# Matmul order inside a projection unit: the two passes that share a stationary block, one after the other or block by block

## Chip, core and metric

The kernel runs on one core of one Trainium2 chip. The metric is the device time of one launch in microseconds (us). TensorE (PE in the profile) does the matmuls and their weight loads (PEld), VectorE is DVE, ScalarE is ACT, GpSimd is POOL, and SyncE is SP, which issues most of the loads from memory.

## What is computed

Two layers of a mixer network over 640 tokens: one tile of 128 context tokens and four tiles of latent tokens, with 1024 features. In each layer the normalised and modulated input `h` goes through one wide input projection, four token mixers (short convolution, grouped-query attention, retention, differential attention) and gated projections that are merged, and then through an output projection:

```python
z = h @ p["w_in"]                                  # 1024 x 3840, split into 16 parts
...                                                # four mixers give y_a .. y_d
gates = jax.nn.sigmoid(h @ p["w_mgate"])           # 1024 x 4096
for i, y in enumerate(branches):                   # y times silu of its own gate path
    term = gates[..., i * D_MODEL:(i + 1) * D_MODEL] * (y @ p["w_branch"][i])
    merged = term if merged is None else merged + term
out = merged @ p["w_out"]                          # 1024 x 1024
x = x + gate * out
```

All of it is float32. The products `h @ w_in`, `h @ w_mgate` and `merged @ w_out` are what the change touches.

## The kernel before

**Three products for one.** A float32 product is made of three products of the reduced type fp32r. Each operand is split into a high part (rounded) and a low part (the rest): `h_hi`, `h_lo` for the input (later the merged activations take the same two buffers), `w_hi`, `w_lo` for the weights. The sum is hi times hi, lo times hi, and hi times lo; lo times lo is left out.

**Chunks.** Weights come in chunks of 1024 x 256 (78 of them, 70 of which feed the units below). A chunk's raw values are loaded by SP (L641) into one of two buffers. ACT rounds them into `w_hi` (L833). The low part is a subtraction, the first half (blocks 0 to 3 of the depth) by DVE (L1035) and the second half (blocks 4 to 7) by POOL (L665). `w_hi` and `w_lo` have two slots, so chunk n is split while chunk n-1 is multiplied, and only when chunk n-2 has been used.

**Units.** A unit is one output tile of a chunk, accumulated in one bank of PSUM (`G0` or `G1` in turn) over 24 matmuls: three passes of eight blocks of 128 along the depth (index `kt`). There are two kinds. A token unit (`ztok`, `out`; matmul at L1339) has a block of `h` as its stationary operand and 256 columns of the weight chunk as the moving one; there are five per chunk, one for each tile of tokens. A feature unit (`zfeat`, `gate`; matmul at L1341) has a block of the weight chunk as stationary operand and 320 columns of `h` (half of the tokens) as the moving one; there are four per chunk. There are 120 token units (24 chunks, 12 in each layer) and 184 feature units (46 chunks).

**The plan.** One list of steps gives every engine its order. A unit stands in it as three entries: `pass` with q=0, `pass` with q=1, and the unit itself, which is the third pass and ends by signalling `big_done`. Small steps of attention and retention (`turn`, `map`, `pt`, `pv` and so on) are spread between these entries, so that TensorE has a pass to do while DVE and ACT work on a softmax. At the start of each layer the chunks for the keys (`dk`) and queries (`dq`) are interleaved unit by unit, since the tiles of `h` only become ready there one after the other (`hturn` is the transposition of one such tile); the chunks `bkv` and `bq` are interleaved in the same way. The split of the next chunk stands some passes after the first of the current one, one pass in these pairs and four elsewhere.

**Waits of a pass.** Each of the three passes waits for its tile of `h` (both parts) and for `w_hi` of its chunk. Only the third pass (i = 2) waits for `w_lo`: `lo_done` from DVE and `lo_pool` from POOL. In a token unit the order is (h_hi, w_hi), (h_lo, w_hi), (h_hi, w_lo), written as (stationary, moving); in a feature unit it is (w_hi, h_hi), (w_hi, h_lo), (w_lo, h_hi).

**Other matmuls that are named below.** The scores of grouped-query attention (`map`, L1419 and L1420) are four matmuls of 320 columns in a row, all with one and the same stationary block `q_stack[:, s.qs % 2, s.h, :]` and with four different moving ranges of `k_stack`:

```python
for out, keys in outs:      # two halves of the 640 keys
    mm(out, q_stack[:, s.qs % 2, s.h, :], k_stack[:, 2 * (s.h // 2) + 1, keys], start=True, stop=False)
    ins = mm(out, q_stack[:, s.qs % 2, s.h, :], k_stack[:, 2 * (s.h // 2), keys], start=False, stop=True)
```

Of the kernel before, what the change touches and what calls it, by code (L numbers as in the profile page):

```python
# [22 lines left out]
KT = DM // P  # L23
# [444 lines left out]
def build(nc, t_in, t_out, x_mid):  # L468
    plan = make_plan()
    ctx = ExitStack()  # L470
    with ctx:  # L471
        def sb(name, shape, dt=F32):
            return ctx.enter_context(nc.sbuf_tensor(name, shape, dt))
# [8 lines left out]
        h_hi = sb("h_hi", [P, KT, TOK], F32R)  # L482
        h_lo = sb("h_lo", [P, KT, TOK], F32R)
        w_raw = sb("w_raw", [P, RAW, WK, CW])
        w_hi = sb("w_hi", [P, 2, WK, CW], F32R)
        w_lo = sb("w_lo", [P, 2, WK, CW], F32R)
# [805 lines left out]
        def _(pe):  # L1292
# [13 lines left out]
            for s in plan:  # L1306
                k = s.kind
                if k in ("pass", "ztok", "zfeat", "gate", "out"):
                    i = s.q if k == "pass" else 2
                    if k == "pass":  # L1310
                        s = s.of
                        k = "main"
                    if i == 0 and s.bank_free:
                        pe.wait_ge(big_evac if s.bank_free[0] == "act" else out_evac, s.bank_free[1])
                    if s.kind == "ztok" and s.dest in ("dk", "dq"):
                        pe.wait_ge(hl_done, NT * s.l + s.t + 1)
                    elif s.kind == "out":
                        pe.wait_ge(ml_done, NT * s.l + s.t + 1)
                    else:
                        pe.wait_ge(hl_done, NT * (s.l + 1))  # L1320
                    w = s.n % 2
                    pe.wait_ge(hi_done, s.pieces)
                    token = s.kind in ("ztok", "out")
                    g = G[s.bank]
                    if token:
                        t = slice(s.t * P, (s.t + 1) * P)
                        order = [(h_hi, w_hi), (h_lo, w_hi), (h_hi, w_lo)]
                    else:
                        half = slice(s.half * HALF, (s.half + 1) * HALF)
                        c = slice(s.blk * P, (s.blk + 1) * P)  # L1330
                        order = [(w_hi, h_hi), (w_hi, h_lo), (w_lo, h_hi)]
                    a, b = order[i]
                    if i == 2:
                        pe.wait_ge(lo_done, s.n + 1)
                        pe.wait_ge(lo_pool, s.lows)
                    for kt in range(KT):
                        first, last = i == 0 and kt == 0, i == 2 and kt == KT - 1
                        if token:
                            ins = mm(g[:, 0:CW], a[:, kt, t], b[:, w, kt, :], start=first, stop=last)  # L1339
                        else:  # L1340
                            ins = mm(g[:, 0:HALF], a[:, w, kt, c], b[:, kt, half], start=first, stop=last)  # L1341
                    if i == 2:
                        ins.then_inc(big_done, 1)
# [191 lines left out]
```

## Time and profile before

| | |
|---|---|
| time, median of 3 runs | 1627.73 us (1622.11 to 1628.13) |
| span of the profiled execution | 1622.5 us |
| PE busy | 1477.6 us, 91% |
| PEld busy | 1431.3 us, 88% |
| DVE busy | 814.6 us, 50% |
| ACT busy | 591.7 us, 36% |
| POOL busy | 364.5 us, 22% |
| granted TensorE clock, mean | 0.974 of full |
| moved from and to memory | 76 GB/s |

The profile is of one execution. Its span runs from the first to the last instruction; the other times are of whole executions and lie from 0.4 us below to 5.6 us above it. PE and PEld overlap: a weight load runs while the matmul before it streams, and a run of matmuls on the same line is drawn as one piece with its count. The duration of a single matmul includes its fill and drain, so what a matmul costs in a row of them is the distance from its start to the start of the next, and that is read as the distance between the starts of two pieces, divided by the count of the first.

### The profile page before, as it was taken

What the parts mean: (1) busy time and instruction counts of PE and PEld (TensorE: products, weight loads), DVE (VectorE), ACT (ScalarE), POOL (GpSimd) and SP (SyncE); (2) the same over time, 40 slices, a digit from 0 to 9 for tenths busy, and PEclk for the clock granted to TensorE, in tenths of its full rate; (3) what the DMA queues carried; (4) which work ended last, traced back from release to release, by engine and by line L of the source; (5) the groups of instructions that cost most, each with busy time, mean ns of one, the idle gap of its engine ahead of it and who ended that gap; (6) DMA issues with size and microseconds to landing.
All of it is one profiled execution on the core that took longest, in us unless ns stands there. A gap on an engine that the chain in (4) does not pass through costs nothing. (4 is left out here: it accounts for less than half of the span.)

```text
span 1622.5 us, 27685 instructions
## 1 busy us (share of the span) xinstructions
PE 1477.6 (91%) x10773; PEld 1431.3 (88%) x10773; DVE 814.6 (50%) x1429; ACT 591.7 (36%) x1098; POOL 364.5 (22%) x225
## 2 busy tenths in 40 slices
PE   4898788898899999999999987899989999999996
PEld 2798778898899999999999887899988999999996
DVE  3563665546444266565554465554643423654354
ACT  5455344323443333232233543342244433222221
POOL 5211012123101332343122111112310123223111
PEclk9999999899999999999999998899999999999998
DMA  9311211122100432343232111101220134213211
GB/s 315 100 56 53 65 33 45 41 66 65 59 27 30 142 116 85 117 157 104 79 111 89 62 45 54 33 27 53 73 65 27 30 119 139 66 34 130 79 40 65
DMA packets 113077, 125.64 MB, mean 77 GB/s; under 512 B 3804, under 2 KB 108856, under 8 KB 112952
## 3 DMA queue, kind: packets, MB, share of 16 engines
q1 hardware_dynamic: 106904, 107.15, 21.0%
q0 software_dynamic: 4640, 15.73, 2.6%
q8 instruction: 91, 1.49, 0.4%
q10 hardware_dynamic: 1408, 0.99, 0.2%
q14 instruction: 34, 0.28, 0.1%
HBM read 117.57 MB, written 6.29 MB: 76 GB/s over the span
## 5 line engine op out<-in xcount | busy, mean ns | idle before, releaser
L665 POOL TENSOR_TENSOR w_lo<-w_raw,w_hi 128x1024 fp32r<-128x1024 f32 (+1 forms) x106 | 238.6, 2262 | 949.3 <-ACT w_hi L833 949.3
L1341 PE MATMUL G<-h_lo,w_hi 128*128 128x320 f32 x1472 | 256.9, 318 | 0.0
L1341 PE MATMUL G<-h_hi,w_hi 128*128 128x320 f32 x1472 | 253.8, 315 | 2.6 <-ACT tg L898 2.6
L1341 PE MATMUL G<-h_hi,w_lo 128*128 128x320 f32 x1472 | 255.4, 317 | 0.0
L1341 PEld LDWEIGHTS G<-h_lo,w_hi 128*128 128x128 f32 x1472 | 230.1, 194 | 0.9
L1341 PEld LDWEIGHTS G<-h_hi,w_hi 128*128 128x128 f32 x1472 | 226.9, 192 | 3.3 <-ACT tg L898 2.9
L1341 PEld LDWEIGHTS G<-h_hi,w_lo 128*128 128x128 f32 x1472 | 229.3, 194 | 0.3
L833 ACT ACTIVATE w_hi<-w_raw 128x1024 fp32r<-128x1024 f32 (+1 forms) x180 | 164.5, 974 | 61.9 <-PE G L1339 48.7
L939 ACT ACTIVATE work<-S,neg_max 128x640 f32<-128x640 f32 (+1 forms) x120 | 84.9, 708 | 231.9 <-DVE neg_max L1167 214.7
L902 ACT ACTIVATE tg<-G 128x320 f32<-128x320 f32 x128 | 55.7, 435 | 280.9 <-PE G L1341 278.0
L1035 DVE TENSOR_TENSOR w_lo<-w_raw,w_hi 128x1024 fp32r<-128x1024 f32 x74 | 113.3, 1532 | 78.5 <-ACT w_hi L833 78.5
L1339 PE MATMUL G<-w_hi,h_hi 128*128 128x256 f32 x960 | 136.1, 284 | 7.1 <-issue 5.2
L1339 PE MATMUL G<-w_hi,h_lo 128*128 128x256 f32 x960 | 135.2, 284 | 0.0
L1339 PE MATMUL G<-w_lo,h_hi 128*128 128x256 f32 x960 | 134.8, 283 | 0.2 <-POOL w_lo L665 0.2
L1339 PEld LDWEIGHTS G<-w_hi,h_hi 128*128 128x128 f32 x960 | 123.5, 192 | 8.2 <-issue 5.5
L1339 PEld LDWEIGHTS G<-w_lo,h_hi 128*128 128x128 f32 x960 | 123.8, 192 | 0.4 <-issue 0.4
L1339 PEld LDWEIGHTS G<-w_hi,h_lo 128*128 128x128 f32 x960 | 123.7, 192 | 0.3
L1099 DVE SCALAR_TENSOR_TENSOR tg<-tg,BK 128x320 f32<-128x320 f32 x96 | 46.6, 486 | 149.8 <-PE BK L1355 138.8
L1167 DVE TENSOR_REDUCE neg_max<-S 128x1 f32<-128x640 f32 x96 | 78.7, 819 | 17.7 <-PE S L1417 9.2
L1438 PE MATMUL TO<-zv,work 128*128 128x64 f32 x672 | 85.3, 271 | 1.4 <-DVE o_s L1187 1.3
L1438 PEld LDWEIGHTS TO<-zv,work 128*128 128x128 f32 x672 | 83.1, 193 | 2.4 <-DVE o_s L1187 1.8
L1417 PE MATMUL S<-k_stack,q_stack 128*128 128x320 f32 (+1 forms) x144 | 40.6, 365 | 41.5 <-ACT work L939 41.3
(219 smaller groups left out, 1936.4 us busy)
## 6 DMA issues: line engine op xcount, KB each, us to landing
w_raw<-in_w_mgate SPq DMA_DIRECT2D x32, 1024.0 KB, 5.6
w_raw<-in_w_in SPq DMA_DIRECT2D x30, 1024.0 KB, 5.4
w_raw<-in_w_ada SPq DMA_DIRECT2D x20, 1024.0 KB, 5.4
w_raw<-in_w_branch SPq DMA_DIRECT2D x32, 256.0 KB, 6.0
w_raw<-in_w_out SPq DMA_DIRECT2D x8, 1024.0 KB, 5.0
merged<-in_w_ada SPq DMA_DIRECT2D x4, 1024.0 KB, 11.0
work<-in_x_sample POOLq DMA_DIRECT2D x4, 512.0 KB, 7.1
za<-in_x_prompt POOLq DMA_DIRECT2D x2, 512.0 KB, 4.2
```

Of the source, the lines that this page charges most:

```text
L665: pool.tensor_tensor(w_lo[:, s.n % 2, a:b, :], raw, w_hi[:, s.n % 2, a:b, :].bitcast(F32), ALU.subtract).then_inc(lo_pool, 1)
L833: nc.scalar.activation(w_hi[:, s.n % 2, a:b, :], raw, ACT.Copy).then_inc(hi_done, 1)
L902: nc.scalar.activation(tg[:, s.tg % 2, :], g[:, 0:HALF], ACT.Tanh, scale=0.5).then_inc(big_evac, 1)
L939: nc.scalar.activation(dst, src, ACT.Exp, bias=neg_max[:, col:col + 1], accum_out=e_sum[:, col:col + 1]).then_inc(exp_done, 1)
L1035: V.tensor_tensor(w_lo[:, s.n % 2, a:b, :], raw_slot(s.slot)[:, a:b, :], w_hi[:, s.n % 2, a:b, :].bitcast(F32), ALU.subtract).then_inc(lo_ ...
L1099: V.scalar_tensor_tensor(out=t_, in0=t_, scalar=1.0, in1=BK[:, 0:HALF], op0=ALU.add, op1=ALU.mult).then_inc(bk_evac, 1)
L1167: V.tensor_reduce(neg_max[:, col:col + 1], S[:, :].rearrange("p (a n) -> p a n", a=2)[:, :, 0:HALF], AX.XY, ALU.max, negate=True).then_inc ...
L1339: ins = mm(g[:, 0:CW], a[:, kt, t], b[:, w, kt, :], start=first, stop=last)
L1341: ins = mm(g[:, 0:HALF], a[:, w, kt, c], b[:, kt, half], start=first, stop=last)
L1417: ins = mm(out, q_stack[:, s.qs % 2, (2 * s.h + comp) % 4, :], k_stack[:, 2 * s.h + comp, keys], start=True, stop=True)
L1438: ins = mm(TO[:, 0:64], p_slot(s.head)[:, i * P:(i + 1) * P], zv[:, vt, v], start=i == 0, stop=i == len(tiles) - 1)
```

## The change

In `order` of the token unit the last two products change places, and the loop over one pass becomes a list `todo`. The first pass of a unit now holds blocks 0 to 3 of the first two products, the second pass blocks 4 to 7 of both, and within a pass the two products of a block follow each other. The third pass stays one product over eight blocks. The two products that are paired have the same stationary block: for a token unit (h_hi, w_hi) and (h_hi, w_lo), for a feature unit (w_hi, h_hi) and (w_hi, h_lo). The wait for `w_lo` moves from the third pass of a token unit to its first; in a feature unit it stays at the third. The number of matmuls, the counts of each pass, the places of all other steps and the other engines' programs are as before.

```diff
                     if token:
                         t = slice(s.t * P, (s.t + 1) * P)
-                        order = [(h_hi, w_hi), (h_lo, w_hi), (h_hi, w_lo)]
+                        order = [(h_hi, w_hi), (h_hi, w_lo), (h_lo, w_hi)]
                     else:
                         half = slice(s.half * HALF, (s.half + 1) * HALF)
                         c = slice(s.blk * P, (s.blk + 1) * P)
                         order = [(w_hi, h_hi), (w_hi, h_lo), (w_lo, h_hi)]
-                    a, b = order[i]
-                    if i == 2:
+                    if i == (0 if token else 2):
                         pe.wait_ge(lo_done, s.n + 1)
                         pe.wait_ge(lo_pool, s.lows)
-                    for kt in range(KT):
-                        first, last = i == 0 and kt == 0, i == 2 and kt == KT - 1
+
+                    if i == 2:
+                        todo = [(kt, *order[2]) for kt in range(KT)]
+                    else:
+                        todo = [(kt, a, b) for kt in range(4 * i, 4 * i + 4) for a, b in order[:2]]
+                    for m, (kt, a, b) in enumerate(todo):
+                        first, last = i == 0 and m == 0, i == 2 and m == KT - 1
                         if token:
                             ins = mm(g[:, 0:CW], a[:, kt, t], b[:, w, kt, :], start=first, stop=last)
```

## Rows read from the trace of the kernel before

**Rows 1.** The page: busy us (share of the span) and instructions of each engine.

```profile
PE 1477.6 (91%) x10773; PEld 1431.3 (88%) x10773; DVE 814.6 (50%) x1429; ACT 591.7 (36%) x1098; POOL 364.5 (22%) x225
```

**Rows 2.** Groups by shape on PE: count, busy us, mean ns, idle before.

```profile
L1341 PE MATMUL G<-h_hi,w_hi 128*128 128x320 f32 x1472 | 253.8, 315 | 2.6 <-ACT tg L898 2.6
L1339 PE MATMUL G<-w_hi,h_hi 128*128 128x256 f32 x960 | 136.1, 284 | 7.1 <-issue 5.2 <-ACT za L891 0.9 <-DVE ra L1279 0.7
```

**Rows 3.** Waits of PE: us in total, times, longest.

```profile
PE S L1417 <- ACT work L939: 41.3, 25, 5.7
...
PE G L1339 <- POOL w_lo L665: 0.2, 1, 0.2
```

**Rows 4.** PE in order of time (start, us), token unit, then feature unit.

```profile
105.43 1.12 PE L1339 MATMUL G<-w_hi,h_hi 128*128 128x256 f32 x8
...
108.31 1.34 PE L1341 MATMUL G<-h_hi,w_hi 128*128 128x320 f32 x8
109.48 1.34 PE L1341 MATMUL G<-h_lo,w_hi 128*128 128x320 f32 x8
```

**Rows 5.** PE in order of time: transposes and what follows them.

```profile
474.71 0.71 PE L1429 MATMUL TP<-cst,work 128*128 128x128 f32 x5
475.26 1.23 PE L1438 MATMUL TO<-zv,work 128*128 128x64 f32 x10
```

**Rows 6.** PE: second of four score matmuls on one block, and their follower.

```profile
433.39 0.31 PE L1420 MATMUL S<-k_stack,q_stack 128*128 128x320 f32 x1
...
433.83 1.33 PE L1341 MATMUL G<-h_lo,w_hi 128*128 128x320 f32 x8
```

**Rows 7.** PEld: weight loads of the same score matmuls, second and third.

```profile
433.24 0.19 PEld L1420 LDWEIGHTS S<-k_stack,q_stack 128*128 128x128 f32 x1
433.39 0.19 PEld L1419 LDWEIGHTS S<-k_stack,q_stack 128*128 128x128 f32 x1
```

**Rows 8.** All engines, start of layer 1: first token unit of chunk dq.

```profile
851.50 1.12 PE L1339 MATMUL G<-w_lo,h_hi 128*128 128x256 f32 x8
...
853.32 2.48 POOL L665 TENSOR_TENSOR w_lo<-w_raw,w_hi 128x1024 fp32r<-128x1024 f32 x1 [0.52 <-ACT w_hi L833]
...
853.55 1.22 PE L1339 MATMUL G<-w_hi,h_hi 128*128 128x256 f32 x8 [0.92 <-ACT za L891]
...
855.94 1.19 PE L1339 MATMUL G<-w_lo,h_hi 128*128 128x256 f32 x8 [0.22 <-POOL w_lo L665]
```

**Rows 9.** Low parts of three token chunks, layer 0: dk, dq, bq.

```profile
53.67 1.22 DVE L1035 TENSOR_TENSOR w_lo<-w_raw,w_hi 128x1024 fp32r<-128x1024 f32 x1
...
64.21 2.67 POOL L665 TENSOR_TENSOR w_lo<-w_raw,w_hi 128x1024 fp32r<-128x1024 f32 x1 [10.93 <-ACT w_hi L833]
...
347.34 2.50 POOL L665 TENSOR_TENSOR w_lo<-w_raw,w_hi 128x1024 fp32r<-128x1024 f32 x1 [9.71 <-ACT w_hi L833]
```

**Rows 10.** PE: the first pass of the first unit of each of them.

```profile
59.67 0.51 PE L1339 MATMUL G<-w_hi,h_hi 128*128 128x256 f32 x2 [0.30 <-DVE h_lo L1080]
...
67.31 1.12 PE L1339 MATMUL G<-w_hi,h_hi 128*128 128x256 f32 x8
...
350.95 0.52 PE L1339 MATMUL G<-w_hi,h_hi 128*128 128x256 f32 x3
```

**Rows 11.** Stretches: span, then busy us of PE, PEld, DVE, ACT, POOL, granted clock, DMA share, GB/s.

```profile
870.00:900.00 30.00, 30.00 (x245) 30.00 (x244) 12.79 (x20) 8.35 (x16) 5.53 (x3) 1.00 0.25 75
829.00:839.00 10.00, 6.89 (x59) 6.72 (x58) 6.51 (x13) 4.18 (x8) 4.72 (x5) 1.00 0.58 205
```

**Rows 12.** PE in order of time, behind a long and a shorter idle time.

```profile
1007.10 0.90 PE L1417 MATMUL S<-k_stack,q_stack 128*128 128x320 f32 x2 [5.67 <-ACT work L939]
1007.80 2.33 PE L1341 MATMUL G<-h_lo,w_hi 128*128 128x320 f32 x8
...
1011.90 0.71 PE L1429 MATMUL TP<-cst,work 128*128 128x128 f32 x5
...
835.54 1.69 PE L1396 MATMUL TP<-merged,za 128*128 128x128 f32 x13 [3.11 <-DVE merged L1066]
```

## The prediction, made before the changed kernel ran

> **What bounds the kernel now.** I read the page first. PE is busy 91% of the span and its weight loads 88%, DVE half of it [rows 1]. The groups by shape say where: one of three groups of 1472 feature matmuls takes 253.8 us, one of three groups of 960 token matmuls 136.1 us [rows 2]; the other two of each kind are alike, so the passes that the change rearranges, 7296 matmuls, are some 1170 of the 1478 busy us. The waits of PE come next: what it waits for is softmax and transposition work of ACT and DVE, 41.3 us in the largest of these waits; for a low part of the weights in a unit it waits once, 0.2 us [rows 3]. So the bound is TensorE's own stream, and what counts is what paces one matmul: its weight load or its moving columns.
>
> The timeline in order of time answers that, by distances between starts. A token unit, 24 matmuls of 256 columns, takes 108.31 - 105.43 = 2.88 us, 120 ns each; eight feature matmuls (320 columns) take 109.48 - 108.31 = 1.17 us, 147 ns each [rows 4]. The 64 columns between the two cost 27 ns, 0.42 ns a column, which is one column per cycle of 2.4 GHz; 256 columns are then 107 ns and 320 columns 133 ns, and 13 ns are left over for each matmul of either kind. A weight load has the same 128 x 128 block in both kinds. If it set the pace, both would have one step. What a load needs when little is streamed is seen at the transposes: 475.26 - 474.71 = 0.55 us for five, 110 ns each [rows 5]. That is under both 120 and 147 ns. The load is hidden behind the stream, with 10 ns to spare in token units and 37 ns in feature units.
>
> **The change part by part.**
>
> *The two products of a block as neighbours.* Nothing is taken away in the code: as many matmuls, each with its own operands. The kernel already has neighbours with one stationary block, the four score matmuls of grouped-query attention, 320 columns wide as in a feature unit. Their loads are all there, 0.19 us each, the second and third matmul of a group like any other [rows 7]. And the step isn't shorter: from the second matmul to the one behind the group it is 433.83 - 433.39 = 0.44 us for three, 147 ns each [rows 6], against 146 to 147 ns in feature units, where the stationary block is new each time [rows 4]. I therefore take 0 for this part. Its bounds: 2432 matmuls (1472 + 960) become the second of a pair. The rows are rounded to 0.01 us, so the step with a shared block is 143 to 150 ns over three, and against 146.5 ns each of the 2432 could gain 3.5 ns, -8.5 us in all, or lose as much, +8.5 us. I take half of that, 4 us, as the low end of the range and a quarter, 2 us, as the high one, since three steps of one group would have to err by the whole of their rounding.
>
> Here a rule of the Trainium skill speaks for a gain. "TensorE: Matmul & The Clock Gate", in the section on the steps of a matmul, says that the load is an instruction of its own so that weights can be loaded once and used by many matmuls, and "Perfetto Trace Analysis", on the most contended engine, takes the busy share of weight loads as a measure of how near TensorE is to its limit. By these, a third fewer loads would matter in a kernel with 88% load time. The rows disagree twice: neighbours on one block still load twice here [rows 7], and the load fits under the stream.
>
> *The half passes.* Each pass still has eight matmuls, so whatever stands between the passes finds the same cover as before (8 x 120 ns or 1.17 us), and the third pass still ends the unit and frees the bank. PSUM accumulates in another order; the three passes of a token unit, with three different products, average the same 120 ns that eight matmuls of 1.17 us give for their width [rows 4]. Cost 0.
>
> *The wait for the low part in feature units* stays at the third pass: 0.
>
> *The wait in token units* moves two passes ahead, by 16 x 120 ns = 1.92 us. Behind it on PE's queue stands everything of the unit, then the next transposition or unit, and so all later work. It can only bind at the first unit of a chunk, 24 times. I compared the end of the low part (DVE's or POOL's subtraction, whichever is later) with the start of the first pass. In 18 chunks it is ready early, the closest of them 59.67 - (53.67 + 1.22) = 4.78 us before. Five are tighter. The tightest ends at 64.21 + 2.67 = 66.88, 0.43 us before PE's 67.31; the loosest at 347.34 + 2.50 = 349.84, 1.11 us before 350.95 [rows 9, 10]; the three others lie between or are equal to it. At the one place where PE does wait for POOL, it starts 0.14 us after POOL's end (855.80 and 855.94) [rows 8]. All five margins are above that, so they hide the wait: 0. If that cover is gone, each costs up to 1.92 us.
>
> The sixth is the first unit of chunk dq in layer 1. Its first pass starts at 853.55, held by work of ACT, when POOL has just begun; the third starts at 855.94, after a short wait for POOL [rows 8]. After the change the first pass starts where the third does now, at 855.94, and PE stands idle from the end of the pass before (851.50 + 1.12 = 852.62) until then, 3.3 us. The unit then takes 24 steps without the 0.4 us that it now loses at the third pass (853.55 + 1.92 = 855.47 against 855.94). Its third pass starts at 855.94 + 1.92 = 857.86 instead of 855.94, and the transposition behind it as much later. So +1.9 us. The late part itself doesn't move: ACT splits the chunk behind its work on a tile of `h`, in an order that the change leaves alone.
>
> Does anything give the 1.9 us back? From 870 to 900 us PE has no gap [rows 11], and the later gaps end with ACT or DVE work that itself starts from PE's results, so the delay is handed on. The split of chunk dv is released by PE's own progress and moves along with it. I take it whole; if another delay covers it, it is 0.
>
> *The clock.* PE idle for 3.3 us could lower the granted clock. After 5.67 us idle it fell: 16 matmuls of 320 columns took 1011.90 - 1007.80 = 4.10 us, a step of 256 ns, against 16 x 0.147 = 2.35 us [rows 12]; 1.2 GHz, the lower of its two levels, would give 320 columns 267 ns, so the engine ran at it. After 3.11 us idle [rows 12] the granted clock stayed at 1.00, 2.4 GHz [rows 11]. 3.3 us is near the second. I take 0, with +1.8 us (4.10 - 2.35) as the other end.
>
> **The sum.** 0 + 0 + 0 + 1.9 + 0 = +1.9 us. Against the profiled execution that is 1622.5 + 1.9 = 1624.4 us; the median of the runs lies 5.2 us above its span, so the forecast is 1627.7 + 1.9 = 1629.6 us. That is no change by what a measurement can tell (0.5%, 8.1 us).
>
> **The rivals.**
>
> *The doubled load goes away, and with it what it costs.* If neighbours on one block needed no second load, or if the 13 ns left over in each step are the price of changing weights, 2432 matmuls lose 13 ns each: -32 us, 1596 us. For it: the overhead is there in both kinds of unit, and nothing else in the rows explains it. Against it: the score matmuls load each time and keep their step of 147 ns [rows 6, 7]. Chance 0.04.
>
> *A part of that gain.* The whole 3.5 ns of the bound: 1627.7 - 8.5 + 1.9 = 1621 us, still within 0.5%. It lies in the forecast's range.
>
> *The low parts come too late at all six tight chunks* (the other side). POOL works through its queue in order, and DVE and ACT stand ahead of it. If its subtraction ended 1.1 us later against PE than in this execution, each of the six would stall PE by up to 1.92 us, and with a clock drop at each (1.8 us) the sum is 6 x (1.92 + 1.8) = 22 us; without drops 11.5 us, 1639 us. It decides from 0.3 us at the tightest (0.43 - 0.14) to 1 us at the loosest. For it: all five margins are below half the length of one POOL subtraction [rows 9]. Against it: what POOL waits for is paced by PE's own progress, so both move together, and PE waits for a low part only once in the whole span [rows 3]. Chance 0.07.
>
> *The change doesn't do what it says*: sharing a block as neighbours takes nothing off TensorE, which is the forecast itself.
>
> **How the numbers follow.** Forecast (within 0.5%) 0.88, gain of over 0.5% 0.05 (the first rival and 0.01 for the tail of the second), loss of over 0.5% 0.07. The range is the forecast's own and holds 0.8 or more: low end, the lowest run 1622.1 + 1.9 - 4 = 1620; high end, the highest run 1628.1 + 1.9 + 2 + 1.8 = 1634.
>
> **What the changed profile would show.** Loads and matmuls still 10773 each, with pieces of count one in turn for the two products of a pair; a step of 120 ns in token units and 147 ns in feature units, in the first two passes as in the third. Near 853 us one idle time of some 3.3 us on PE ended by POOL's low part, with a granted clock of 1.00 behind it; no such wait at the other five. Everything before 853 us at the same times as now, and everything behind it 1.9 us later. The prediction is wrong if the step in the first two passes is shorter than in the third, or if waits for the low part add up to more than 4 us.

## The result: 0.44% slower, and where the time went

| | before | after |
|---|---|---|
| time, median (10 runs each) | 1626.71 us (1622.11 to 1629.69) | 1633.41 us (1630.55 to 1635.42) |
| span of the profiled execution | 1622.5 us | 1631.6 us |
| mean granted TensorE clock in it | 0.974 | 0.970 |

The ratio is 1.0044, with an interval of 1.0033 to 1.0055: slower by 6.7 us in the medians, clear of the noise, and within the 0.5% that was called no change. Which execution of before was profiled is not on record. In all runs that list both, the time of an execution is 1.7 to 1.9 us above its span, so by an estimate it took about 1624.3 us, 2.4 below the median. The one of after stands at its median. So the two traces lie 9.1 us apart where the medians lie 6.7.

The page of after, its busy times and two of its groups (line, engine, shape, count, busy us, mean ns, idle before); they answer to [rows 1, 2]:

```profile
PE 1483.8 (91%) x10773; PEld 1438.0 (88%) x10773; DVE 815.6 (50%) x1429; ACT 592.2 (36%) x1098; POOL 365.3 (22%) x225
...
L1345 PE MATMUL G<-h_lo,w_hi 128*128 128x320 f32 x1472 | 446.8, 316 | 0.0
...
L1343 PE MATMUL G<-w_lo,h_hi 128*128 128x256 f32 x960 | 237.2, 284 | 0.0
```

No matmul and no load is gone: 10773 of each, as before. The groups of the paired products show nearly twice the busy time of [rows 2] (446.8 against 253.8 us), but that is how they are drawn: each matmul now overlaps neighbours of the other group, and the union of single ones is longer than that of a run. The mean of one, 316 and 284 ns, is what it was.

The timeline of PE in after, the end of the first feature unit's second pass, its third pass and the start of the next unit (start us, duration):

```profile
109.60 0.31 PE L1345 MATMUL G<-h_lo,w_hi 128*128 128x320 f32 x1
109.74 0.31 PE L1345 MATMUL G<-h_hi,w_hi 128*128 128x320 f32 x1
109.89 0.31 PE L1345 MATMUL G<-h_lo,w_hi 128*128 128x320 f32 x1
110.04 1.34 PE L1345 MATMUL G<-h_hi,w_lo 128*128 128x320 f32 x8
111.21 0.31 PE L1345 MATMUL G<-h_hi,w_hi 128*128 128x320 f32 x1
```

Paired neighbours start 0.14 to 0.15 us apart, and the unpaired third pass takes 1.17 us for eight, 146 ns each, as in [rows 4]. Pairing changed nothing in the step.

The wait of PE for the low part in after (us in total, times, longest), which answers to [rows 3]:

```profile
PE G L1343 <- POOL w_lo L665: 3.2, 1, 3.2
```

One wait has grown, from 0.2 to 3.2 us, and it occurs once. This is the place, PE in order of time, in after; it answers to [rows 8]:

```profile
854.04 1.12 PE L1343 MATMUL G<-w_hi,h_lo 128*128 128x256 f32 x8
858.41 0.55 PE L1343 MATMUL G<-w_hi,h_hi 128*128 128x256 f32 x1 [3.25 <-POOL w_lo L665]
...
859.40 0.41 PE L1343 MATMUL G<-w_hi,h_hi 128*128 128x256 f32 x1
859.61 0.41 PE L1343 MATMUL G<-w_lo,h_hi 128*128 128x256 f32 x1
...
861.96 1.91 PE L1343 MATMUL G<-w_hi,h_lo 128*128 128x256 f32 x8
863.67 2.04 PE L1400 MATMUL TP<-merged,work 128*128 128x128 f32 x16
...
865.67 0.28 PE L1343 MATMUL G<-w_lo,h_hi 128*128 128x256 f32 x1
865.79 0.28 PE L1343 MATMUL G<-w_hi,h_hi 128*128 128x256 f32 x1
```

and the stretch around it (span, then busy us of PE, PEld, DVE, ACT, POOL, granted clock, DMA share, GB/s):

```profile
855.00:865.00 10.00, 6.75 (x38) 6.62 (x37) 3.34 (x2) 1.67 (x4) 3.28 (x3) 0.66 0.50 173
```

PE stands idle for 3.25 us and then runs at 1.2 GHz: a step of 213 ns (859.40 to 859.61) instead of 120, eight matmuls in 863.67 - 861.96 = 1.71 us instead of 0.96. At 865.67 us the step is 120 ns again.

To split the 9.1 us between the two traces I took the same instruction in each: the transposition of tile 2 in layer 1, the first matmul of chunk dv, and that of chunk bkv in layer 1. In before:

```profile
844.93 1.95 PE L1396 MATMUL TP<-merged,zv 128*128 128x128 f32 x16
...
880.69 1.12 PE L1339 MATMUL G<-w_hi,h_hi 128*128 128x256 f32 x8
...
1131.42 1.20 PE L1339 MATMUL G<-w_hi,h_hi 128*128 128x256 f32 x8
```

In after:

```profile
847.46 1.73 PE L1400 MATMUL TP<-merged,zv 128*128 128x128 f32 x14
...
887.49 0.28 PE L1343 MATMUL G<-w_hi,h_hi 128*128 128x256 f32 x1
...
1140.44 0.36 PE L1343 MATMUL G<-w_hi,h_hi 128*128 128x256 f32 x1
```

The lag is 2.5 us at the first, 6.8 us at the second and 9.0 us at the third, and 9.1 at the end. So 2.5 us had been lost before the moved wait could act, 4.3 us around the wait, and 2.2 us in the attention of layer 1 behind it. The first 2.5 us are the clock alone, and 1.5 of them arise at one place (the same matmuls lie 1.0 us apart at 580 us and 2.5 at 600 us). At 586 us PE waits 1.83 us for a scaled tile of the retention's keys, and behind this wait it runs at half clock in after and not in before; the stretch in before, then in after, and PE behind the wait in after:

```profile
580.00:592.00 12.00, 10.17 (x74) 9.38 (x74) 7.21 (x9) 2.28 (x5) 5.89 (x4) 1.00 0.65 208
```

```profile
580.00:592.00 12.00, 10.17 (x64) 9.94 (x63) 7.66 (x7) 3.01 (x6) 6.90 (x5) 0.86 0.65 208
...
586.39 1.08 PE L1455 MATMUL TO<-zv,work 128*128 128x64 f32 x8 [1.83 <-DVE work L1217]
...
589.45 1.95 PE L1345 MATMUL G<-h_hi,w_lo 128*128 128x320 f32 x8
591.23 0.31 PE L1345 MATMUL G<-h_hi,w_hi 128*128 128x320 f32 x1
```

Eight matmuls in 1.78 us instead of 1.17. The same stretch in e7 below, which has the old order and differs from before in one wait at a later place:

```profile
580.00:592.00 12.00, 10.17 (x63) 9.68 (x62) 6.98 (x8) 2.12 (x5) 5.73 (x4) 0.86 0.65 208
```

It has lost the clock there too, and so has every other trace of the runs below; the one of before is the exception. So this part belongs to the difference between single executions and not to the change.

Of the 2.2 us behind, 1.5 arise at one place as well, a wait of 1.61 us for DVE in the attention (946.7 us in before, 953.5 us in after). In before the granted clock stays at 1.00 around it (943 to 958 us), in after it is 0.89 (950 to 965 us), and the lag grows from 6.8 to 8.3 us. The clock also fell there in e4 and e6 below, which have no idle time at dq of that length, so it can't be tied to the moved wait.

### The profile page after: what moved, and what is told of

It is laid out like the page before. It is cut to its first block and busy times, and to the rows that moved or that the text cites. A ratio compares the mean times of both kernels' runs of the same rounds, so it can differ in the third digit from the quotient of the medians.

```text
span 1631.6 us, 27685 instructions
## 1 busy us (share of the span) xinstructions
PE 1483.8 (91%) x10773; PEld 1438.0 (88%) x10773; DVE 815.6 (50%) x1429; ACT 592.2 (36%) x1098; POOL 365.3 (22%) x225
## 5 line engine op out<-in xcount | busy, mean ns | idle before, releaser
L1345 PE MATMUL G<-h_hi,w_hi 128*128 128x320 f32 x1472 | 453.2, 320 | 2.6 <-ACT tg L898 2.6
L1345 PE MATMUL G<-h_lo,w_hi 128*128 128x320 f32 x1472 | 446.8, 316 | 0.0
L1345 PEld LDWEIGHTS G<-h_hi,w_hi 128*128 128x128 f32 x1472 | 285.5, 194 | 4.2 <-ACT tg L898 2.9
L1345 PEld LDWEIGHTS G<-h_lo,w_hi 128*128 128x128 f32 x1472 | 285.9, 194 | 0.0
L1345 PE MATMUL G<-h_hi,w_lo 128*128 128x320 f32 x1472 | 258.8, 320 | 0.0
L1343 PE MATMUL G<-w_hi,h_hi 128*128 128x256 f32 x960 | 239.4, 286 | 9.4 <-issue 5.2
L1343 PE MATMUL G<-w_lo,h_hi 128*128 128x256 f32 x960 | 237.2, 284 | 0.0
L1345 PEld LDWEIGHTS G<-h_hi,w_lo 128*128 128x128 f32 x1472 | 233.1, 197 | 0.2
L1343 PEld LDWEIGHTS G<-w_hi,h_hi 128*128 128x128 f32 x960 | 185.1, 193 | 10.8 <-issue 9.0
L1343 PEld LDWEIGHTS G<-w_lo,h_hi 128*128 128x128 f32 x960 | 185.3, 193 | 0.0
```

## The experiments

Two theories stood at the start of the experiments. **W**: only the moved wait costs, by its idle time and by the clock that falls behind it. **P**: the pairing itself costs, by way of the clock, since 4.8 of the 6.7 us are more than the wait's own 1.9. "Before" in the table is the median of executions of the kernel before that were taken along with the run, on the same chip. The ratio is estimated from all executions and need not be the quotient of the two medians.

| run | what | median us | before us | ratio and interval |
|---|---|---|---|---|
| after | the change | 1633.41 | 1626.71 | 1.0044, 1.0033 to 1.0055 |
| e1_wait_only | wait moved, no pairing | 1633.75 | 1627.37 | 1.0041, 1.0029 to 1.0053 |
| e2_pair_feature | feature units paired | 1626.77 | 1627.37 | 0.9995, 0.9985 to 1.0006 |
| e3_first_unit_old | paired, first token units old | 1627.62 | 1627.37 | 1.0002, 0.9990 to 1.0013 |
| e4_early_split | the change, dq split early | 1622.81 | 1627.37 | 0.9981, 0.9972 to 0.9990 |
| e5_before_early_split | before, dq split early | 1626.00 | 1626.52 | 0.9997, 0.9986 to 1.0008 |
| e6_busy_delay | before, 2.4 us of work at dq | 1627.51 | 1626.52 | 1.0011, 0.9998 to 1.0024 |
| e7_wait_dq_only | wait moved in one unit | 1634.20 | 1626.52 | 1.0055, 1.0037 to 1.0073 |
| e10_filled_wait | the change, wait filled with work | 1631.17 | 1626.94 | 1.0026, 1.0015 to 1.0037 |
| e11_early_again | as e4 | 1624.60 | 1626.94 | 0.9985, 0.9976 to 0.9993 |
| e12_before_early_again | as e5 | 1627.44 | 1626.94 | 0.9997, 0.9984 to 1.0009 |
| e8_same_block | one block for a whole unit | 1626.00 | 1626.94 | one run |
| e9_split_columns | two halves per token matmul | 2001.85 | 1626.52 | one run |

### Wait and pairing apart

e1_wait_only, against the kernel before:

```diff
-                    if i == 2:
+                    if i == (0 if token else 2):
                         pe.wait_ge(lo_done, s.n + 1)
```

> Only the wait moves: token units wait for the low part of the weights at their first pass, all matmuls stay in the old order. Theory W (the loss is the moved wait: 1.9 us of idle time at the first unit of chunk dq in layer 1, and the clock that drops behind it, 2.2 us in the changed kernel's trace, and whatever the shifted work adds): 4 to 7 us slower than before, one PE wait for POOL's w_lo of about 3.2 us near 856 us, granted clock under 1 behind it. Theory P (the pairing of products itself costs, through the granted clock or the step): at most 2 us slower than before, no more than 1.9 for the idle time.

e2_pair_feature, against the changed kernel:

```diff
-                        order = [(h_hi, w_hi), (h_hi, w_lo), (h_lo, w_hi)]
+                        order = [(h_hi, w_hi), (h_lo, w_hi), (h_hi, w_lo)]
...
-                    if i == (0 if token else 2):
+                    if i == 2:
...
-                    if i == 2:
-                        todo = [(kt, *order[2]) for kt in range(KT)]
+                    if i == 2 or token:
+                        todo = [(kt, *order[i]) for kt in range(KT)]
```

> Only the pairing, and only in the 184 feature units, where no wait moves; token units are as before. Theory W: no change against before within 1.5 us, steps of 147 ns in all three passes, mean granted clock as before. Theory P: 2 us or more slower, with more time at half clock. The rival that neighbours on one block save the second load: 1472 x 13 ns = 19 us faster.

The wait alone brings 6.4 us, the whole loss. Pairing the 184 feature units, 1472 of the 2432 pairs, brings nothing (-0.6 us, an interval around 1). P falls. The rival that the second load of a pair goes away, and 13 ns with it, falls as well: 19 us would have shown.

e3_first_unit_old, against the changed kernel:

```diff
                         order = [(h_hi, w_hi), (h_hi, w_lo), (h_lo, w_hi)]
+                        if s.t == 0:
+                            order = [(h_hi, w_hi), (h_lo, w_hi), (h_hi, w_lo)]
...
-                    if i == (0 if token else 2):
+                    if i == (0 if token and s.t > 0 else 2):
...
-                    if i == 2:
-                        todo = [(kt, *order[2]) for kt in range(KT)]
+                    if i == 2 or (token and s.t == 0):
+                        todo = [(kt, *order[i]) for kt in range(KT)]
```

> The change, except that the first unit of every token chunk keeps the old order and waits for the low part at its third pass. All other units are paired, 2112 or so of the 2432 pairs. Theory W: as before within 1.5 us, the 3.2 us wait for POOL near 856 us is gone and only the 0.9 us and 0.2 us of before are left. Theory P: 3 to 5 us slower than before, since nearly all pairs are still there.

Nearly all pairs in token and feature units, and no loss (+0.3 us). PE at the first unit of dq in this kernel shows the two short waits of [rows 8] again:

```profile
858.25 1.22 PE L1345 MATMUL G<-w_hi,h_hi 128*128 128x256 f32 x8 [0.92 <-ACT za L891]
859.30 1.12 PE L1345 MATMUL G<-w_hi,h_lo 128*128 128x256 f32 x8
860.64 1.19 PE L1345 MATMUL G<-w_lo,h_hi 128*128 128x256 f32 x8 [0.22 <-POOL w_lo L665]
```

e7_wait_dq_only, against the kernel before:

```diff
-                    if i == 2:
+                    if i == (0 if (s.kind, s.l, s.dest, s.t) == ("ztok", 1, "dq", 0) else 2):
                         pe.wait_ge(lo_done, s.n + 1)
```

> The wait moves to the first pass in one unit only, the first of chunk dq in layer 1; no pairing, all other 23 token chunks wait as before. W with one place: the whole loss, 5.5 to 7 us slower than before, as with the wait moved everywhere. If the other five tight chunks add stalls that the one profiled execution doesn't show: 2 to 4 us slower.

One wait in one unit out of 304 gives the whole loss, 7.7 us (the interval, 6.0 to 11.9 us, holds the 6.7). The five other tight chunks have no part in it.

### What the wait costs beyond its 1.9 us

e6_busy_delay, against the kernel before, and e10_filled_wait, the same lines (`if i == 0 and ...`) in the changed kernel, ahead of its wait for the low part:

```diff
+                    if i == 0 and (s.kind, s.l, s.dest, s.t) == ("ztok", 1, "dq", 0):
+                        for x in range(20):
+                            mm(g[:, 0:CW], h_hi[:, x % KT, t], w_hi[:, w, x % KT, :], start=True, stop=True)
                     for kt in range(KT):
```

> The kernel before with 20 more matmuls of 256 columns (2.4 us, into a bank that the next matmul clears) in front of the first unit of chunk dq in layer 1: the third pass comes 1.9 us later than before, as in the change, but TensorE works in that time instead of standing idle. If the idle time costs more than its length because the clock falls behind it (W), this costs only its length: 1.5 to 3 us slower than before. If any delay at this place costs 6 us, since it only shifts the later work against the clock's changes, it is 5 to 7 us slower.

> The whole change, with 20 more matmuls of 256 columns (2.4 us, cleared by what follows) ahead of the one wait for POOL at the first unit of chunk dq in layer 1, so that TensorE's idle time there falls from 3.2 us to about 0.9 and 0.5 us while the delay of the work stays. If the excess over 1.9 us is the clock that falls behind the idle time: 1.5 to 3 us slower than before, no half clock within 10 us behind the wait. If it comes from the pairing or from the delay itself: 5.5 to 7 us slower, as the change.

PE around the added matmuls in e6, then the stretch with its clock:

```profile
853.37 1.12 PE L1342 MATMUL G<-w_lo,h_hi 128*128 128x256 f32 x8
855.41 2.66 PE L1338 MATMUL G<-w_hi,h_hi 128*128 128x256 f32 x20 [0.93 <-ACT za L891]
857.90 1.12 PE L1342 MATMUL G<-w_hi,h_hi 128*128 128x256 f32 x8
...
852.00:862.00 10.00, 9.07 (x76) 8.87 (x75) 4.86 (x4) 4.01 (x8) 4.11 (x4) 1.00 0.44 147
```

The work behind is as late as in the change, but PE is idle for 0.93 us instead of 3.25, and the delay costs 1.0 us in the medians (-0.3 to 3.9 by the interval), which its length of 1.9 us fits and a loss of 6.7 doesn't (the means of its executions and of before lie 1.9 us apart). In e10, with every pair and the moved wait, 4.2 us (2.4 to 6.0) are left of 6.7; both expectations miss this, it lies between them. In its profiled execution the clock stayed at 1.00 at the place:

```profile
858.04 2.66 PE L1334 MATMUL G<-w_hi,h_hi 128*128 128x256 f32 x20 [0.93 <-ACT za L891]
...
855.00:865.00 10.00, 9.07 (x77) 8.86 (x76) 4.67 (x4) 3.65 (x7) 4.11 (x4) 1.00 0.48 160
```

The profiled executions of e1 and e7, with 3.26 us of idle time like the change's, kept full clock there. This is the stretch of e7:

```profile
853.00:863.00 10.00, 6.74 (x58) 6.57 (x57) 4.31 (x6) 3.29 (x8) 4.05 (x4) 1.00 0.49 171
```

Both are the fastest of their runs (1630.83 and 1628.90 us), and the others of the same kernels are 1.8 to 11.6 us slower. All but one of the others also have a lower mean clock than the profiled one of their kernel (in e7 0.962 to 0.970 against 0.973), which fits a fall, there or elsewhere; no trace of them shows where. So the same idle time is followed by a fall of the clock in the trace of after and by none in these two. Where it fell, in the trace of after, the stretch from tile 2's transposition to chunk dv grew by 4.3 us. The idle time accounts for 1.9 of it, which leaves 2.4 us for the fall.

The traces also show a loss that arises elsewhere. e6 and e7 have the same delay at dq, worked through in one and idle in the other, and both keep full clock there. This is the same wait of PE in each at two later places, first in e6, then in e7:

```profile
1045.51 0.56 PE L1420 MATMUL S<-k_stack,q_stack 128*128 128x320 f32 x2 [1.94 <-ACT work L939]
...
1231.91 0.76 PE L1432 MATMUL TP<-cst,work 128*128 128x128 f32 x5 [1.28 <-ACT q_stack L923]
```

```profile
1044.93 0.90 PE L1417 MATMUL S<-k_stack,q_stack 128*128 128x320 f32 x2 [1.93 <-ACT work L939]
...
1234.77 0.77 PE L1429 MATMUL TP<-cst,work 128*128 128x128 f32 x5 [1.28 <-ACT q_stack L923]
```

e7 is 0.6 us ahead at the first and 2.9 us behind at the second, so it loses 3.4 us in between; e1 loses 3.3 us on e10 in the same stretch. The granted clock from 1040 to 1060 us is 1.00 in e6 and e10 and 0.83 in e7 and e1. But it is 0.83 in e3 as well, which has no such idle time:

```profile
1040.00:1060.00 20.00, 17.21 (x107) 16.68 (x106) 10.16 (x19) 5.83 (x14) 3.23 (x3) 0.83 0.21 67
```

So falls of the clock in the attention of layer 1 differ between traces by some 3 us of time, and no trace ties them to the idle time.

The mean granted clock of every execution is on record, and it says more than one trace. In the mean it was 0.9719 in the 77 executions of before taken with these runs, 0.9691 in after, 0.9688 in e1 and 0.9682 in e7. So the kernels with the idle time spend more time at half clock: for after, 0.0028 x 1627 / 0.5 = 9.1 us more. What that costs is an estimate. In the trace of after, 3.4 us at half clock near 586 us (0.88 over 14 us) cost 1.5 us, in a stretch where PE is hardly idle. By this price the 9.1 us cost 4.0 us, and with the 1.9 us of idle time that is nearly the whole 6.3 us between the means (1633.36 and 1627.08 us). Between executions of one kernel, whose falls lie at all sorts of places, 0.001 of clock goes with only 0.75 us, which makes it 2.1 us.

The two delays filled with work agree with W only in part. In e6 the mean clock is 0.9736, no lower than before's 0.9727 on its chip. In e10 it is 0.9700 against 0.9717, lower although the wait is filled.

### The stall taken away at its cause

e4_early_split and e11_early_again, against the changed kernel; e5 and e12 have the same lines in the kernel before:

```diff
     assert not later and not due
+    at = [i for i, s in enumerate(out) if s.kind == "split" and (s.l, s.src, s.col) == (1, "w_in", D_Q)][0]
+    dq = out.pop(at)
+    to = [i for i, s in enumerate(out) if s.kind == "hturn" and (s.l, s.t) == (1, 2)][0]
+    out.insert(to, dq)
     return number(out)
```

> The whole change, with the split of chunk dq of layer 1 moved ahead of the transposition of tile 2, so that its parts are ready when the first unit asks for them. Every pair is there, the idle time is taken away at its cause. Theory W: the waits at 853 us (0.9 and 0.2 us before, 3.2 us after the change) are gone, 1 us faster to 1 us slower than before. Theory P: 3 to 5 us slower than before.

> The kernel before, old order and old wait, with the split of chunk dq of layer 1 moved ahead of the transposition of tile 2. If only idle time counts (theory W) and the pairing is worth nothing, it comes out as the changed kernel with the same move did: 3 to 5 us faster than before, with a granted clock of 0.975 to 0.977. If the pairing had brought part of that gain, it is only 1 to 2 us faster (the 0.9 and 0.2 us of waiting).

> Pairing and early split of chunk dq, again, now on the same chip as the kernel without pairing (next run). If the pairing is worth nothing, the two agree within 2 us of each other, both 1 to 4 us faster than before.

> Early split of chunk dq without pairing, beside the one with pairing. If the pairing is worth nothing: within 2 us of it. If the 3 us between the two that different calls gave is the pairing's work once no low part is late: 3 us slower than it.

With the split of dq ahead, every pair in place and the wait at the first pass, the loss is gone, and PE hardly stops there, 0.16 of 20 us. The stretch in e4:

```profile
845.00:865.00 20.00, 19.84 (x168) 19.64 (x167) 10.47 (x24) 12.52 (x25) 5.56 (x6) 1.00 0.39 139
```

In the medians it is 4.6 us faster than before on one chip (3.1 by the ratio) and 2.3 us on another, and both intervals exclude no change. Without pairing the same move brought 0.5 us and -0.5 us, nothing, where W expected 3 to 5 us in e5. So twice the paired version came out some 3 us ahead of the other (e11 against e12: 1624.60 and 1627.44 us on one chip, where the two were expected within 2 us). My theory has no place for that. The steps don't differ (below). In the two profiled executions (spans 1626.2 and 1626.5 us) the matmuls, counted through, stay 0.3 to 0.4 us apart from 100 us to the end, so in them all pairs together cost or gained nothing. The executions of each overlap (1622.43 to 1627.97, and 1622.57 to 1631.97 us). The mean clock is higher in e11 (0.9741 against 0.9722), which at 0.75 us for 0.001 goes with 1.4 of the 2.2 us between their means. It stays open whether the pairing shifts how often the clock falls, or whether 11 and 12 runs are too few.

### What a shared block is worth

e8_same_block, against the kernel before:

```diff
-                            ins = mm(g[:, 0:CW], a[:, kt, t], b[:, w, kt, :], start=first, stop=last)
+                            ins = mm(g[:, 0:CW], a[:, 0, t], b[:, w, kt, :], start=first, stop=last)
...
-                            ins = mm(g[:, 0:HALF], a[:, w, kt, c], b[:, kt, half], start=first, stop=last)
+                            ins = mm(g[:, 0:HALF], a[:, w, 0, c], b[:, kt, half], start=first, stop=last)
```

> Every matmul of a unit uses the stationary block kt = 0 of its operand (the moving operand is as before), so eight neighbours in a row have the same block instead of two; this changes what is computed. If a load of an unchanged block costs what any load costs and is hidden: steps of 120 and 147 ns, 10773 loads, time as before within 5 us. If the 13 ns above the streamed columns are the price of a changed block, 7 of 8 matmuls lose it: 6384 x 13 ns = 83 us faster.

This kernel leaves out seven of the eight blocks of each stationary operand, so only its times are of use. PE in order of time in this kernel:

```profile
106.43 1.12 PE L1339 MATMUL G<-w_lo,h_hi 128*128 128x256 f32 x8
107.39 1.34 PE L1341 MATMUL G<-h_hi,w_hi 128*128 128x320 f32 x8
108.57 1.33 PE L1341 MATMUL G<-h_lo,w_hi 128*128 128x320 f32 x8
```

Eight on one and the same block take 0.96 us and 1.18 us, as with eight different ones, and the run lasts 1626.00 us, 83 us above what the other theory gave. The 13 ns beyond the streamed columns are not the price of a new block; what they are stays open.

e9_split_columns, against the kernel before:

```diff
-                            ins = mm(g[:, 0:CW], a[:, kt, t], b[:, w, kt, :], start=first, stop=last)
+                            mm(g[:, 0:P], a[:, kt, t], b[:, w, kt, 0:P], start=first, stop=False)
+                            ins = mm(g[:, P:CW], a[:, kt, t], b[:, w, kt, P:CW], start=False, stop=last)
```

> What a weight load costs when the neighbour has the same block: in token units each matmul of 256 columns is made of two of 128 columns, one behind the other, on the same stationary block (2880 more matmuls, same result). If the load is done again and sets the pace (110 ns, as at the transposes), a block takes 220 ns instead of 120: 288 us slower. If the second of two neighbours needed no load, it would take 67 ns (128 columns and the 13 ns): 177 ns a block, 165 us slower, with fewer than 13653 loads or loads that are shorter.

Loads and matmuls of pairs on one block, all engines in order of time, then PE late in the run, then two stretches:

```profile
125.22 0.19 PEld L1340 LDWEIGHTS G<-w_hi,h_hi 128*128 128x128 f32 x1
125.28 0.27 PE L1340 MATMUL G<-w_hi,h_hi 128*128 128x128 f32 x1
125.33 0.19 PEld L1339 LDWEIGHTS G<-w_hi,h_hi 128*128 128x128 f32 x1
125.39 0.28 PE L1339 MATMUL G<-w_hi,h_hi 128*128 128x128 f32 x1
...
1787.34 0.30 PE L1339 MATMUL G<-w_hi,h_hi 128*128 128x128 f32 x1 [2.61 <-issue]
...
1790.04 0.41 PE L1339 MATMUL G<-w_hi,h_lo 128*128 128x128 f32 x1
1790.25 0.41 PE L1340 MATMUL G<-w_hi,h_lo 128*128 128x128 f32 x1
...
1899.69 0.41 PE L1339 MATMUL G<-w_hi,h_hi 128*128 128x128 f32 x1
1899.90 0.41 PE L1340 MATMUL G<-w_hi,h_hi 128*128 128x128 f32 x1
...
900.00:980.00 80.00, 80.00 (x719) 80.00 (x718) 19.48 (x43) 11.53 (x16) 10.52 (x9) 1.00 0.18 57
1860.00:1990.00 130.00, 129.91 (x609) 129.72 (x609) 17.12 (x34) 6.61 (x10) 6.95 (x9) 0.50 0.04 17
```

L1339 and L1340 are the two halves of one block. The second load comes 0.11 us behind the first and takes the same 0.19 us: sharing saves nothing even where the step is no longer that of the moving columns (128 of them, by the 0.42 ns a column of the prediction, are 53 ns). That the load sets this step is argued and not shown by itself; the ten matmuls of 64 columns in [rows 5] take 103 ns each (from 475.26 us to the next matmul at 476.29), so halving the columns hardly shortens it. At 111 ns (80 us for 719) a block costs 222 ns instead of 120, 2880 x 0.102 = 294 us. Measured were 375 us. Most of the rest is a thing I hadn't expected: after 2.61 us of idle time at 1787 us the clock fell to half within 3 us and stayed there up to PE's last matmul at 1990 us, with PE busy throughout; 130 us for 609 is a step of 213 ns. In 200 us that is some 940 matmuls at 102 ns too much, 96 us. The 15 us by which 294 + 96 overshoot were not traced.

## Why the prediction came out as it did

The median of 1633.41 us lies in the range of 1620 to 1634, near its upper end, and the ratio within 0.5%, so the forecast case held. The loss was 6.7 us where the sum gave 1.9, and that the range holds it is partly luck: its high end has 2 us in it for the pairing, which was worth nothing, and without them it would end at 1632. By its own steps:

- *Pairing is worth 0.* Right, and now shown rather than bounded: e2 and e3 are as before, and e8 keeps its steps with eight equal blocks in a row. The rival that the load goes away falls: no run saved a load or shortened a step. The Trainium skill, in "TensorE: Matmul & The Clock Gate", on the steps of a matmul, says that weights can be loaded once and used by many matmuls; in these traces each matmul brings its own load, and neither two (after) nor eight neighbours (e8) on one block change that.
- *The load is hidden, 110 ns under 120 and 147.* The size fits: in e9 each load has a step of 111 ns to itself, below 120 and 147.
- *One chunk stalls, the other five don't.* Right. One wait for POOL, 3.25 us where I had 3.3, and e7 gives the whole loss with that one.
- *+1.9 us of idle time, handed on whole.* The place and the size are right. That its removal gives it back, and more, is shown by e4 and e11.
- *The clock: 0, with +1.8 as the other end.* This term was mis-sized, and it is the step of the sum that failed. I put the 3.3 us beside one idle time of 3.11 us after which the clock had stayed at 1.00 [rows 11, 12] and took that for the answer. In the trace of after it fell behind 3.25 us, at a cost of 2.4 us at the place. One trace shows one outcome: 1.83 us at 586 us had no fall in before and one in every other trace, 3.11 us at 835 us had none in any of the thirteen traces other than e9's, and 3.26 us had none in the traces of e1 and e7. So the length of the idle time alone doesn't say whether the clock falls behind it. It seems to add a chance of a fall, and what counts in a median is that chance times its price; how often it fell was not counted.
- *Everything before 853 us at the same times.* Wrong by 2.5 us in the traces, by falls of the clock that are not the change's (1.5 us of it at 586 us).
- *The rival of six stalls* named the same mechanism with its clock part, but needed five more stalls; none of them came.

Of the median's 6.7 us, 1.9 are the idle time. That the other 4.8 come with the moved wait is shown by e7. That they are the clock is shown in part: 2.4 us in one trace at the place, filling the wait with work brings 6.7 down to 4.2 (e10), a busy delay without the moved wait costs 1.0 (e6), and the mean clock of the executions is lower by what would cost 2.1 to 4.0 us, by the estimate above. Whether the falls that make up the rest stand behind this wait or in the attention behind it is not shown.

## What to carry to other kernels

A neighbour with the same stationary block saved nothing in these fp32r matmuls, neither at a step set by the moving columns (120 and 147 ns) nor at the shorter one of e9 (111 ns). Look first at what paces the stream, by the distances between starts. When matmuls are reordered, list which operand each pass now needs first; a late half of a buffer that two passes had covered turns into idle time at the one place where its producer is queued behind something else, and here moving the producer ahead (e4, e11) came out better than the old order at that place (e3). Price idle time on TensorE at its length and a share of the half clock that can follow, and compare several executions, and their mean clocks, before a trace's clock is taken as typical.

## What the runs showed of the hardware that I had not expected

- The stream of 128-column matmuls in e9 held full clock while it had it (80 us at 1.00), but once the clock had fallen behind 2.61 us of idle time it never got it back in 200 us of unbroken work (130 us at 0.50, a step of 213 ns). The stream of 256 columns in after was back at full clock 7 us after its first half-clock matmul (858.41 to 865.67 us). Behind the same wait of 2.61 us, at 1548 us in the trace of before, the clock stayed at 1.00.
- 3.25 us of idle time was followed by half clock in one execution and by full clock in two others, at the same place of nearly the same program.
- The mean granted clock differs between executions of one kernel, from 0.964 to 0.978 in the 77 of before, and the time follows it by 0.75 us for 0.001.
- Eight loads in a row of one unchanged block take the time of eight different ones.
